# Decoder block on eight cores: row buffers for the last four row blocks, early residuals, and a norm shared by three engines

## What was changed

Blocks 12 to 15 get row buffers of their own, cut from `As` and `Ms`, which the recurrence has finished with; their x is loaded in one go after the store of block 6, and the residual of each is taken in the odd merge steps from 25 on. For blocks 11, 12 and 13 VectorE does the first pass of the norm alone; ACT multiplies by the scale and POOL adds the bias, each behind the other. Block 14 and block 15 keep the whole norm on VectorE.

```diff
@@ schedule()
             if o % 2:
-                ev += [(b1 + 0.54, ("bn", o // 2)), (b1 + 1.35, ("res", o // 2 + 1)), (b2 + 1.3, ("nrm", o // 2))]
+                ev += [(b1 + 0.54, ("bn", o // 2)), (b2 + 1.3, ("nrm", o // 2))]
+                if o < 22:
+                    ev.append((b1 + 1.35, ("res", o // 2 + 1)))
+        if t >= 25 and t % 2:
+            ev.append((b2 + 1.32, ("res", 12 + (t - 25) // 2)))
...
         ev += [(b + 1, ("ys", 2 * tt)), (b + 1, ("ys", 2 * tt + 1)), (b + 1, ("bn", tt))]
-        if tt < 15:
-            ev.append((b + 1, ("res", tt + 1)))
         ev.append((b + 1, ("nrm", tt)))
@@ buffers and waits
+        SHARED = (11, 12, 13)
+        def row_of(tt):
+            return row[tt % NROW] if tt < 12 else (As, As, Ms, Ms)[tt - 12][:, 1024 * (tt % 2):1024 * (tt % 2) + 1024]
...
+        def done_norm(tt):
+            return (s_yp, tt - 10) if tt in SHARED else (s_yo, tt + 1 if tt < 11 else tt - 2)
@@ sp_program
             for tt in range(16):
-                sp.wait_ge(s_yo, tt + 1)
-                sp.dma_start(out=y_d[tt], in_=row[tt % NROW]).then_inc(d_y[tt % NROW], 16)
-                if tt + NROW < 16:
+                sp.wait_ge(*done_norm(tt))
+                sp.dma_start(out=y_d[tt], in_=row_of(tt)).then_inc(d_y[tt % NROW], 16)
+                if tt + NROW < 12:
                     sp.wait_ge(d_y[tt % NROW], 16 * (tt // NROW + 1))
                     sp.dma_start(out=row[tt % NROW], in_=xres_d[tt + NROW]).then_inc(d_row[tt % NROW], 16)
+                if tt == 6:
+                    sp.wait_ge(s_hg, 32)
+                    for last in range(12, 16):
+                        sp.dma_start(out=row_of(last), in_=xres_d[last]).then_inc(d_last[last - 12], 16)
@@ act_program
+                elif kind == "nrm" and e[1] in SHARED:
+                    x = row_of(e[1])
+                    act.wait_ge(s_rs, e[1] + 1)
+                    act.wait_ge(s_yg, e[1] + 1)
+                    act.activation(out=x, in_=x, func=AF.Identity, scale=mv[e[1] % 2][:, 3:4]).then_inc(s_ysc, 1)
@@ residual(tt), on VectorE
-                dve.wait_ge(d_row[tt % NROW], 16 * (tt // NROW + 1))
+                if tt < 12:
+                    dve.wait_ge(d_row[tt % NROW], 16 * (tt // NROW + 1))
+                else:
+                    dve.wait_ge(d_last[tt - 12], 16)
@@ normalise(tt), on VectorE
                 dve.scalar_tensor_tensor(out=x, in0=x, scalar=m[:, 0:1], in1=bcb[1], op0=ALU.subtract, op1=ALU.mult).then_inc(s_yg, 1)
+                if tt in SHARED:
+                    return
                 dve.wait_ge(s_rs, tt + 1)
@@ pool_program
                     pool.wait_ge(s_ve, tt + 1)
                     if tt >= 2:
-                        pool.wait_ge(s_yo, tt - 1)
+                        pool.wait_ge(*done_norm(tt - 2))
                     pool.tensor_tensor(out=m[:, 3:4], in0=m[:, 2:3], in1=col(C_MHALF), op=ALU.pow).then_inc(s_rs, 1)
+                elif kind == "nrm" and e[1] in SHARED:
+                    x = row_of(e[1])
+                    pool.wait_ge(s_ysc, e[1] - 10)
+                    pool.wait_ge(d_bc[2], 16)
+                    pool.tensor_tensor(out=x, in0=x, in1=bcb[2], op=ALU.add).then_inc(s_yp, 1)
```

More of the change, by code:

```diff
@@ L406, in build @@
         d_y = [sem("d_y%d" % i) for i in range(NROW)]
+        d_last = [sem("d_last%d" % i) for i in range(4)]
+        s_ysc = sem("s_ysc")
+        s_yp = sem("s_yp")
         s_xb = sem("s_xb")
@@ L905, in residual @@
             def residual(tt):
-                x = row[tt % NROW]
-                dve.wait_ge(d_row[tt % NROW], 16 * (tt // NROW + 1))
+                x = row_of(tt)
+                if tt < 12:
+                    dve.wait_ge(d_row[tt % NROW], 16 * (tt // NROW + 1))
+                else:
+                    dve.wait_ge(d_last[tt - 12], 16)
                 dve.wait_ge(d_bc[0], 16)
@@ L911, in moments @@
             def moments(tt):
-                x, st_, m = row[tt % NROW], stats[tt % 2], mv[tt % 2]
+                x, st_, m = row_of(tt), stats[tt % 2], mv[tt % 2]
                 for hf in range(2):
@@ L923, in normalise @@
             def normalise(tt):
-                x, m = row[tt % NROW], mv[tt % 2]
+                x, m = row_of(tt), mv[tt % 2]
                 dve.wait_ge(s_ysum, 2 * tt + 2)
@@ L1078, in dve_program @@
                     tt, hf = e[1] // 2, e[1] % 2
-                    x = row[tt % NROW][:, 512 * hf:512 * hf + 512]
+                    x = row_of(tt)[:, 512 * hf:512 * hf + 512]
                     at = [n_ for n_, e_ in enumerate(SLOTS) if e_ == ("o", e[1])][0]
```

## The program it belongs to

```python
q, k, v, g_attn, u_lru, g_lru, gate_logits = split(x @ w_in + b_in)
y_a = (dilated_attention(rope(q), rope(k), v) * silu(g_attn)) @ w_attn_proj
y_b = (rg_lru(causal_conv(u_lru)) * silu(g_lru)) @ w_lru_proj
merged = sigmoid(gA) * y_a + sigmoid(gB) * y_b
out = merged @ w_out + b_out
z = alpha * x + out                      # alpha = 2 ** 0.25
y = (z - mean(z)) * rsqrt(var(z) + 1e-5) * gain + bias
```

## Where the time went without the edit

| | |
|---|---|
| time, median of 3 runs | 1222.1 us (1218.88 to 1224.59) |
| the profiled execution | 1221.19 us |
| its span on the slowest core (core 7) | 1219.6 us |
| spans of all cores | 1211.2 to 1219.6 us |
| TensorE matmul busy | 1082.5 us (89%) |
| VectorE busy | 834.1 us (68%) |
| ScalarE busy | 571.8 us (47%) |
| POOL busy | 401.9 us (33%) |

### Its profile

How to read it: one execution, slowest core, us unless ns; L and a number is a source line. 1 busy time by engine, 2 the same in 40 slices (tenths; PEclk the granted TensorE clock), 3 DMA queues, 4 the chain that set the end, 5 groups by cost and what they waited for, 6 DMA issues and landing times.

```text
span 1219.6 us, 24936 instructions; the slowest of 8 cores (1211.2 to 1219.6 us)
## 1 busy us (share of the span) xinstructions
PE 1082.5 (89%) x7712; PEld 554.0 (45%) x7712; DVE 834.1 (68%) x1118; ACT 571.8 (47%) x764; POOL 401.9 (33%) x513
## 2 busy tenths in 40 slices
PE   3669999997999889989899988678999999999992
PEld 1345565545474535464545553223444443444441
DVE  0245585697684695954876946877677677789678
ACT  2116555664735555626465544466555344452110
POOL 2233321222412133313132324585454443421201
PEclk9779999998999989989999998799999999999997
DMA  9994453432533234423344331999776565666623
GB/s 151 198 170 116 99 141 74 85 85 65 152 84 96 63 96 110 123 59 99 72 105 115 110 49 31 174 185 147 111 103 96 84 134 112 115 129 144 143 82 121
DMA packets 79567, 135.08 MB, mean 111 GB/s; under 512 B 10192, under 2 KB 41040, under 8 KB 79440
## 3 DMA queue, kind: packets, MB, share of 16 engines
q0 software_dynamic: 42448, 62.75, 34.4%
q1 hardware_dynamic: 36992, 70.74, 18.5%
HBM read 172.46 MB, written 8.39 MB: 148 GB/s over the span
## 4 chain that ended last, share of the span: by engine, by line
PE 64%; DVE 13%; issue 9%; DMA 8%; ACT 2%; POOL 2%; DVEq 1%; SPq 1%; POOLq 0%; ACTq 0%
PE pA L524 12%; PE pSS L524 8%; PE pT L524 6%; PE pB L524 5%; DMA s_XT<-xT 5%; PE pY L691 4%; PE pA L632 4%; PE pB L700 3%; PE pSS L557 3%; DVE s_arena L897 2%; DMA s_wbf<-s_arena 2%; PE pT L632 2%; DVE s_arena L867 2%; PE pX L681 2%; PE pA L666 2%
## 5 line engine op out<-in xcount | busy, mean ns | idle before, releaser
L1173 POOL TENSOR_TENSOR s_arena<-s_arena 128x512 f32<-128x512 bf16 (+1 forms) x120 | 158.3, 1320 | 375.7 <-ACT s_arena L764 218.7
L524 PE MATMUL pA<-s_XT,s_wbf 128*128 128x512 bf16 (+1 forms) x1000 | 240.3, 387 | 26.4 <-DMA s_XT<-xT 16.9
L1107 POOL DMA_DIRECT2D s_wbf<-win x176 | 96.3, 549 | 242.2 <-PE pA L524 91.5
L867 DVE TENSOR_TENSOR s_arena<-s_wbf,s_arena 128x512 f32<-128x512 bf16 (+1 forms) x120 | 93.4, 779 | 108.6 <-DMA s_wbf<-s_arena 105.6
L524 PEld LDWEIGHTS pA<-s_XT,s_wbf 128*128 128x128 bf16 x1000 | 96.1, 100 | 151.4 <-issue 51.2
L738 ACT ACTIVATE s_arena<-pSS 128x1024 bf16<-128x1024 f32 x96 | 98.3, 1024 | 82.1 <-PE pSS L570 81.6
L524 PE MATMUL pT<-s_XT,s_wbf 128*128 128x512 bf16 (+1 forms) x480 | 118.7, 392 | 12.2 <-DMA s_XT<-xT 5.7
L880 DVE TENSOR_TENSOR s_arena<-s_arena 128x512 bf16<-128x512 f32 (+1 forms) x120 | 108.1, 901 | 21.3 <-DVE s_arena L867 18.4
L524 PE MATMUL pSS<-s_XT,s_wbf 128*128 128x512 bf16 x512 | 120.1, 380 | 0.0
L524 PE MATMUL pB<-s_XT,s_wbf 128*128 128x512 bf16 x376 | 94.8, 397 | 9.1 <-DMA s_XT<-xT 3.9
L1144 POOL TENSOR_SCALAR s_arena<-s_CB,s_cst 128x128 bf16<-128x128 bf16 x128 | 92.1, 733 | 31.3 <-PE pB L666 18.3
(11 more groups left out here) (156 smaller groups left out, 1808.9 us busy)
## 6 DMA issues: line engine op xcount, KB each, us to landing
s_wbf<-win POOLq DMA_DIRECT2D x176, 256.0 KB, 4.9
s_arena<-tab SPq DMA_DIRECT2D x68, 512.0 KB, 4.2
s_wbf<-s_arena SPq DMA_DIRECT2D x232, 64.0 KB, 2.2
s_XT<-xT POOLq DMA_DIRECT2D x8, 1024.0 KB, 16.4
s_arena<-xres SPq DMA_DIRECT2D x16, 512.0 KB, 3.6
y<-s_arena SPq DMA_DIRECT2D x16, 512.0 KB, 2.8
s_arena<-bd POOLq DMA_DIRECT2D x40, 64.0 KB, 5.0
s_XT<-wlp POOLq DMA_DIRECT2D x8, 256.0 KB, 7.7
```

The costliest lines, as they stand in the source:

```text
L524: ins = pe.matmul(dst, lhsT=w[:, 128 * kc:128 * kc + 128], rhs=mov(kc), start=(kc == 0), stop=(kc == 7))
L867: dve.tensor_tensor(out=t2[:, 0:cols], in0=ks[i % NKS][:, 0:cols], in1=TB[p % NTB][:, 512 + c0:512 + c0 + cols], op=ALU.mult).then_inc(s_t ...
L1107: pool.dma_start(out=wbf[b], in_=win_d[key[0]]).then_inc(d_w[b], 16)
L1173: pool.tensor_tensor(out=t1[rope % NT1][:, 0:cols], in0=kn[rope % NKN][:, 0:cols], in1=TB[p % NTB][:, c0:c0 + cols], op=ALU.mult).then_inc ...
```

## A guess before measuring

The prediction took VectorE to bound the kernel in the tail, with TensorE pacing the merge steps. 7.8 us leaving VectorE minus 2.1 us given back made 5.7 us, hence 1216.4 us, between 1211.5 and 1221.

## Timing with the edit

Faster: a run takes 0.52% less time than it did.

The kernel takes 1216.62 us after the change (median of 7 runs, 1214.08 to 1217.45) against 1222.1 us before (median of 7 runs, 1218.88 to 1232.48). The ratio is 0.9948, with a 95% interval of 0.9925 to 0.9971: about half a per cent faster, clear of the noise, though the interval can't say on which side of 0.5% it lies.

A forecast was written before the change was run, and what follows sets the result against it.

The forecast's parts named there:

- VectorE bounds the tail: Last blocks: VectorE operations stand end to end from 1184 us to the last pass at 1215.21; matmuls over at about 1198.
- The gap of 0.90 us ahead of a weighting: Merge steps: TensorE sets the pace, VectorE has gaps of 0.90 us; one early residual every second step should nearly fit.
- 7.8 us leave VectorE: Tail: three residuals (3.4 us) and the second norm passes of blocks 11, 12 and 13 (4.4 us) leave VectorE.
- 2.1 us are given back: Block 14's second pass: VectorE, ready at 1201.0, waits until 1203.1 for POOL's power, delayed by bias additions; 2.1 us lost.
- the 5.2 forecast: POOL's time per shared block, with addition, scale, power and handing over: about 5.2 us, against 4.3 left to VectorE.
- The other side: Four residual loads hold up merge-step weight loads and POOL's additions run much slower: 1229 us; slower by over 0.5%: 0.05.

## Afterwards

### Why the prediction was right

The main cause of the measured 5.5 us is that VectorE, which sets the end of the kernel once the matmuls are over, has 5.08 us less to do and to wait for from the moments of row block 11 to the last pass of block 15 (below, "the tail"): 26.33 us instead of 31.41, the same on all eight cores. The rest of the difference between the medians is within their scatter.

*VectorE bounds the tail.* The prediction read that from its nearly gapless timeline behind the last merge step, and it held. Work taken from it there shortened the kernel; the same work put into the merge steps was free: from the twelfth merge step from the end to block 11's moments, all cores take 87.60 to 87.62 us with it and without it. The gap of 0.90 us ahead of a weighting closed, and in the 50 us from 1110 us TensorE was busy for 49.7 to 50.0 us in both kernels.

*7.8 us leave VectorE.* As a count of operations this is right: three residuals of 1.14 us and three second passes of 1.46. As a list of gains by part it would have misled. With only the residuals moved, the tail lost 1.22 us, not 3.42. The residual had stood between the variance and the norm, in the time that POOL's power takes; without it the second pass waits for the power, 2.19 us after the variance instead of 2.77, and in block 11 it now waits too. With only the norm shared, the tail lost 1.45 to 1.86 us and not 4.4, mainly since stores came later and VectorE waited 0.96 and 1.20 us (slowest core) for the loads into the reused buffers. Shared second passes take the wait for the power off VectorE for three blocks, and own buffers take away the wait for the loads. So the sum was right only because both parts came together.

*2.1 us are given back.* It was 7.80 - 5.08 = 2.72 us; this is the term that was mis-sized, and its reason was only in part the one given. The prediction let VectorE run free up to block 14's second pass and put the whole loss into one wait there, for a power that stands behind POOL's additions. Its sizes for POOL were close: rounds of 5.40 and 5.33 us against the 5.2 forecast, the addition 2.35 us instead of 2.2, the scale 1.15 instead of 1.1. Block 14's power ended 14.65 us after the first addition began (1201.11 against 1186.46), forecast 14.4. But VectorE was not ready for it 2 us earlier; its first pass of block 14 ended at 1200.70, 14.24 us after the same mark, where the forecast had 12.3. It had lost that time on the way: the first passes of blocks 13 and 14 took 2.28 and 2.26 us instead of 1.28. With the addition cut to 128 columns the tail was 24.35 us, so the full one costs 1.98 us: 1.00 in block 13, where VectorE waits for no power at all, and 0.98 in block 14. A further 0.74 us of the 7.8 stay away even then; 0.54 of it is block 14's own second pass waiting for the power, with no residual between (6.28 us for the block, where 6.88 - 1.14 = 5.74 would be left).

*What the prediction had not seen.* VectorE and POOL hold each other. A pass of VectorE over two SBUF operands stands still while POOL adds: the two first passes above each ended about 1.1 us behind the addition. When POOL did block 14's power first and the addition next, the power came 1 us sooner, and yet the tail grew from 26.33 to 27.20 us, as the second pass was held for 3.14 us. And POOL's power stands still while such a pass runs: it lasts 0.55 to 0.57 us without one and 1.44 to 1.59 with one, ending 0.40 to 0.44 us after it. The prediction took 1.45 us for the power, the length beside a residual, as POOL's own work. The Trainium skill, in "SBUF — State Buffer", section "Who interferes with whom", says that a VectorE instruction with two SBUF inputs contends with a GpSimd instruction that reads SBUF, and that the order of issue decides which of the two blocks. The traces agree in both directions: the pass issued 0.28 us after an addition took 3.14 us, and the power issued 0.11 us after a pass took 1.58.

How much of the 1.98 us the hold costs by itself no run measured alone, but the rows leave little for the queue in front of the power. Block 13's 1.00 us is the hold. In block 14, had the first pass run freely, it would have ended at 1199.72; the power, started at 1199.58, would then have taken its short 0.55 us and let the second pass start at about 1200.4, which is 1.94 us after the first pass began, the same as with the short addition (1199.55 to 1201.49). That is an estimate, and by it block 14's 0.98 us is the hold as well.

*The other side.* The four loads at once raised the traffic to 176 to 184 GB/s between 1110 and 1160 us, from 134 to 143, and held up nothing: the merge steps lasted the same to 0.02 us.

The time forecast, 1216.4 us, and the time measured, 1216.62 us, agree better than the terms do, and that is luck: the tail was sized 0.6 us too short, a loss of 2 us was put down to one wait where it came from held passes, and the medians scatter by more than these differences.

### What to carry to other kernels

Before moving an operation off the engine that bounds a stretch, see what it covers: a residual between a variance and its use is free time for another engine's latency, and taking three residuals of 1.14 us away won 0.4 us each until the operation that waited was moved too. When work goes to a helper engine that also serves the critical engine with small results, add up the helper's whole round (here 5.4 us against 4.35) and look at what it blocks while it runs, and at what blocks it: a power of 0.56 us showed as 1.45 to 1.59 whenever it was issued behind a pass with two SBUF inputs. Compare the same operation at several places of the trace before its duration is taken for its work. Measure such a change in the stretch that it touches: here the tail repeats to 0.02 us, while cores arrive at it up to 8 us apart.

### What the hardware showed that was not expected

VectorE's pass over 1024 columns with two SBUF inputs took 1.28 us alone, and 2.26, 2.28 and 3.14 us when it started more than 1 us before the end of POOL's addition of 2.35 us; it ended about 1.1 us after the addition in each case (1195.38 against 1194.29, 1200.70 against 1199.62, 1206.00 against 1204.91). VectorE's moments, with one SBUF input, took their usual 1.27 us when they started 0.34 us into such an addition (1186.80, the addition from 1186.46 to 1188.81).

The hold goes the other way too. POOL's power of a single column took 0.55 to 0.57 us in 348 of the 768 cases in the traces of the kernels before, after and of the four experiments, 336 of them beside an operation of VectorE with one input in PSUM. It took 1.44 to 1.59 us in the other 420, wherever a pass or residual with two SBUF inputs was running at its start, and ended 0.40 to 0.44 us after it. So most of what looks like the latency of a small operation on POOL was here the operation of VectorE beside it. No run changed this hold alone. POOL's addition of 128 columns took 0.45 us.
